# Router logits of two token tiles in one run of products with the router's columns standing, turned back by two transposes

**Profile.** How to read it: one execution, slowest core, us unless ns; L and a number is a source line. 1 busy time by engine, 2 the same in 40 slices (tenths; PEclk the granted TensorE clock), 3 DMA queues, 4 the chain that set the end, 5 groups by cost and what they waited for, 6 DMA issues and landing times.

```text
span 1711.7 us, 20220 instructions
## 1 busy us (share of the span) xinstructions
PE 1624.6 (95%) x7870; PEld 1350.8 (79%) x7870; DVE 1522.1 (89%) x1212; ACT 1037.9 (61%) x865; POOL 440.8 (26%) x225
## 2 busy tenths in 40 slices
PE   3999999998999999999999989899999999999992
PEld 3787777887788888888888869788888888888881
DVE  5898977467899999999999988899999999999997
ACT  7521113225777777777777634587777777777762
POOL 2122222223235332222322100014523232222310
PEclk9899999998999999999999999899999999999996
DMA  9799643306999999999999875399999999999986
GB/s 353 229 351 350 238 153 114 153 37 238 408 351 384 383 385 387 387 384 379 384 391 389 324 290 224 118 341 375 386 380 390 383 387 387 379 387 388 382 314 259
DMA packets 130906, 552.89 MB, mean 323 GB/s; under 512 B 28357, under 2 KB 47329, under 8 KB 81657
## 3 DMA queue, kind: packets, MB, share of 16 engines
q1 hardware_dynamic: 97514, 503.30, 77.2%
q0 software_dynamic: 18432, 33.60, 5.2%
q10 hardware_dynamic: 14864, 14.69, 2.5%
HBM read 534.69 MB, written 50.37 MB: 342 GB/s over the span
## 4 chain that ended last, share of the span: by engine, by line
PE 89%; DVE 6%; ACT 3%; DMA 2%; issue 1%; POOL 0%; SPq 0%; DVEq 0%; ACTq 0%
PE ps L1983 13%; PE ps L1986 13%; PE ps L1990 13%; PE ps L2000 7%; PE ps L2003 7%; PE ps L2007 6%; PE ps L1825 3%; PE ps L1826 3%; PE ps L1827 3%; PE ps L1777 3%; PE ps L2033 2%; PE ps L1955 2%; PE ps L1957 1%; PE ps L2133 1%; PE ps L1956 1%; PE ps L1858 1%
## 5 line engine op out<-in xcount | busy, mean ns | idle before, releaser
L1582 DVE TENSOR_TENSOR unit_low<-unit,unit_high 128x2048 fp32r<-128x2048 f32 x384 | 856.8, 2288 | 5.1 <-ACT unit_high L1060 5.1
L1060 ACT ACTIVATE unit_high<-unit 128x2048 fp32r<-128x2048 f32 x384 | 735.5, 1915 | 60.6 <-DMA unit<-in_moe_w_up_dram 21.5
L838 POOL DMA_INDIRECT expert_rows<-y_out,assignment x64 | 224.8, 3513 | 780.4 <-DVE y_out L1611 757.3
L1983 PE MATMUL ps<-unit_high,block_columns_high 128*128 128x512 f32 x1024 | 280.6, 396 | 4.5 <-ACT block_columns_high L982 4.5
L1990 PE MATMUL ps<-unit_high,block_columns_low 128*128 128x512 f32 x1024 | 274.4, 390 | 0.7 <-DVE block_columns_low L1587 0.7
L1986 PE MATMUL ps<-unit_low,block_columns_high 128*128 128x512 f32 x1024 | 274.5, 390 | 0.1
L1986 PEld LDWEIGHTS ps<-unit_low,block_columns_high 128*128 128x128 f32 x1024 | 192.2, 188 | 41.6 <-DVE unit_low L1582 0.5
L1990 PEld LDWEIGHTS ps<-unit_high,block_columns_low 128*128 128x128 f32 x1024 | 192.1, 188 | 41.4 <-DVE block_columns_low L1587 1.2
L1983 PEld LDWEIGHTS ps<-unit_high,block_columns_high 128*128 128x128 f32 x1024 | 188.1, 189 | 40.9 <-ACT block_columns_high L982 5.4
L2000 PE MATMUL ps<-unit_high,act_columns_high 128*128 128x512 f32 x512 | 143.3, 402 | 1.8 <-ACT act_columns_high L1079 1.8
L1079 ACT ACTIVATE act_columns_high<-ps 128x512 fp32r<-128x512 f32 x64 | 38.3, 599 | 172.3 <-PE ps L2033 172.3
(11 more groups left out here) (247 smaller groups left out, 1959.9 us busy)
## 6 DMA issues: line engine op xcount, KB each, us to landing
unit<-in_moe_w_gate_dram SPq DMA_DIRECT2D x128, 1024.0 KB, 7.8
unit<-in_moe_w_up_dram SPq DMA_DIRECT2D x128, 1024.0 KB, 7.4
unit<-in_moe_w_down_dram SPq DMA_DIRECT2D x128, 1024.0 KB, 8.4
cond_w<-in_w_ada_dram SPq DMA_DIRECT2D x80, 512.0 KB, 5.9
y_in<-expert_rows SPq DMA_DIRECT2D x16, 1024.0 KB, 7.1
x_rows<-in_x_dram SPq DMA_DIRECT2D x8, 1024.0 KB, 9.8
cond_w<-in_w_ada_dram SPq DMA_DIRECT2D x8, 1024.0 KB, 11.0
in_w<-in_w_in_even_dram ACTq DMA_DIRECT2D x12, 512.0 KB, 9.5
```

The source lines that it names most:

```text
L838: g.indirect_dma_start(out=y_dram[l], out_offset=bass.IndirectOffsetOnAxis(ap=index, axis=0), in_=src[:, :], in_offset=None, bounds_check= ...
L1060: a.activation(high[k][:, :], raw[i % SLOTS][:, :], ACT.Copy).then_inc(unit_high, 1)
L1582: v.tensor_tensor(low[i % SLOTS][:, :], raw[i % SLOTS][:, :], high[k][:, :].bitcast(F32), ALU.subtract)\
L1983: mm(dst, xT_hi[:, q, :], high[k][:, cols], start=q == 0, stop=False)
```

**Timings so far.**

| | us |
|---|---|
| time, median of 3 runs | 1716.66 (1715.85 to 1716.78) |
| span of the profiled execution | 1711.7 |
| TensorE busy in it | 1624.6 (95%) |
| VectorE busy | 1522.1 (89%) |
| ScalarE busy | 1037.9 (61%) |
| TensorE's share of the chain that ended last | 89% |
| the logits' products, layer 0: first to last start | 310.3 to about 400 |
| the logits' products, layer 1: first to last start | 1022.1 to 1083.4 |

**Task.**

```python
        x = x + g_m * y                                   # after the mixer
        h = rmsnorm(x, norm_ffn_g[l]) * (1 + sc_f) + sh_f
        y = hier_moe(h, w_group_router[l], b_group_router[l], w_expert_router[l], ...)
        x = x + g_f * y

def hier_moe(...):
    g_logits = (hf @ w_gr + b_gr).astype(jnp.float32)
    g_prob = jax.nn.softmax(g_logits, axis=-1)
    g_sel = jnp.argmax(g_logits, axis=-1).astype(jnp.int32)
    e_logits = (hf @ w_er + b_er).astype(jnp.float32).reshape(t_tok, N_GROUPS, EXPERTS_PER_GROUP)
    e_logits = e_logits[rows, g_sel]
    top_v, top_i = lax.top_k(e_logits, TOP_K)
    ...
    y = routed_experts(hf, expert_id, gate, w_gate, w_up, w_down)
```

**Change tried.** For tiles 0 to 3 of each layer, `entry_logits` is replaced by two new steps. `pair_logits` takes two tiles at once: the 36 router columns of a slab stand, and 256 token columns of the two tiles move, 8 products in f32, which leave the logits as 36 rows of 256 tokens in PSUM. ScalarE copies these to SBUF (`pair_columns`), and `pair_rows` turns them back with two transposes, one for each tile. Tiles 4 to 7 keep `entry_logits`. In layer 0 a pair's products stand where the second tile's logits stood (tiles k = 2 and 4), and its transposes in the middle of the next tile; in layer 1 the products stand in the iterations t = 3 and 5 and the transposes in t = 4 and 6, so that t = 2 has neither. The two column buffers of the tiles become halves of one tile, and the places of the logits in their PSUM bank change (`logit_at`). Some semaphores of the program's start are merged; these lines are cut below.

```diff
-        hTt = [at(f"h_tile_columns{s}", [P, KD, P], Z0 + (8 + 4 * s) * KB) for s in range(2)]
+        hT_pair = at("h_pair_columns", [P, KD, 2 * P], Z0 + 8 * KB)
+        hTt = [hT_pair[:, :, s * P:(s + 1) * P] for s in range(2)]
+        PAIRS = ((0, 1), (2, 3))
...
+        pair_T = [at("pair_logits0", [P, 2 * P], SD), take[1]("pair_logits1", [P, 2 * P])]
...
+        PAIR = PL[0:NR, 0:2 * P]
+
+        def logit_at(l, t):
+
+            last = PARTS[l][-1][0]
+            return (t - last) * NR if t >= last else 2 * P + t * NR
...
             def entry_columns(l, t, half=None):
                 n = l * NT + t
                 act.wait_ge(n_T, columns_done(l, t, half or 0))
-                if n >= 2:
+                if t in (0, 1) and l:
+                    act.wait_ge(logit_done, NT)
+                elif t in (2, 3):
+                    act.wait_ge(pair_done, l * len(PAIRS) + 1)
+                elif t in (4, 5):
+                    act.wait_ge(pair_done, l * len(PAIRS) + 2)
+                elif t >= 6:
                     act.wait_ge(logit_done, n - 1)
...
+            def pair_columns(l, i):
+
+                act.wait_ge(pair_done, l * len(PAIRS) + i + 1)
+                if l == 0:
+                    act.wait_ge(ya_ready, NT)
+                if i:
+                    act.wait_ge(logit_done, l * NT + PAIRS[i - 1][1] + 1)
+                a.activation(pair_T[l][0:NR, :], PAIR, ACT.Copy).then_inc(pair_kept, 1)
...
                 if k + 1 < NT:
                     tile_high(k + 1)
+                if k in (3, 5):
+                    pair_columns(0, k // 2 - 1)
...
+                if k in (4, 6):
+                    pair_columns(1, k // 2 - 2)
                 if 0 <= k - 2:
                     entry_squares(1, k - 2)
                     entry_columns(1, k - 2)
...
-                v.tensor_tensor(lg, PL[:, t0 * NR:t1 * NR].rearrange("p (t r) -> p t r", r=NR),
+                at0 = logit_at(l, t0)
+                v.tensor_tensor(lg, PL[:, at0:at0 + n * NR].rearrange("p (t r) -> p t r", r=NR),
...
-                    last = mm(PL[:, t * NR:(t + 1) * NR], hTt[t % 2][:, k, :], r_w[l][:, k, :],
+                    last = mm(PL[:, logit_at(l, t):logit_at(l, t) + NR], hTt[t % 2][:, k, :], r_w[l][:, k, :],
                               start=k == 0, stop=k == KD - 1)
                 last.then_inc(logit_done, 1)
+
+            def pair_logits(l, i):
+                pe.wait_ge(n_T_kept, columns_done(l, PAIRS[i][1]))
+                for k in range(KD):
+                    last = mm(PAIR, r_w[l][:, k, :], hT_pair[:, k, :], start=k == 0, stop=k == KD - 1)
+                last.then_inc(pair_done, 1)
+
+            def pair_rows(l, i):
+                pe.wait_ge(pair_kept, l * len(PAIRS) + i + 1)
+                for j, t in enumerate(PAIRS[i]):
+                    nc.tensor.transpose(PL[:, logit_at(l, t):logit_at(l, t) + NR], pair_T[l][0:NR, j * P:(j + 1) * P],
+                                        ident[0:NR, 0:NR]).then_inc(logit_done, 1)
...
-                    if 0 < k < NT - 1 and i == KD + 6:
+                    if k in (2, 4) and i == KD + 6:
+                        pair_logits(0, k // 2 - 1)
+                    if k in (3, 5) and i == KD:
+                        pair_rows(0, k // 2 - 1)
+                    if 4 < k < NT - 1 and i == KD + 6:
                         entry_logits(0, k - 1)
...
                 last.then_inc(pool_T, 1)
-                if t >= 2:
+                if t in (3, 5):
+                    pair_logits(1, t // 2 - 1)
+                if t in (4, 6):
+                    pair_rows(1, t // 2 - 2)
+                if t >= 6:
                     entry_logits(1, t - 2)
                 pe.wait_ge(pool_kept, t + 1)
```

More of the change, by code:

```diff
@@ L403, in hybrid_trunk @@
         consts = sem("consts")
-        made_ready, pool_scaled = sem("made_ready"), sem("pool_scaled")
+        made_ready, start_rstd = sem("made_ready"), sem("rstd_then_pool_w")
         dve_chain, act_chain, pool_chain = sem("dve_chain"), sem("act_chain"), sem("pool_chain")
-        vec_T, vec_ready, c_exp_ready = sem("vec_T"), sem("vec_ready"), sem("c_exp_ready")
+        start_T, start_columns, start_act = sem("start_T"), sem("start_columns"), sem("start_act")
         acc_init = sem("acc_init")
@@ L411, in hybrid_trunk @@
         acc_ready, part_summed = sem("acc_ready"), sem("part_summed")
-        mod_cols0, mod_ready0 = sem("mod_cols0"), sem("mod_ready0")
         row_out, row_stored = sem("row_out"), sem("row_stored")
-        x_ss, x_rstd, x_normed = sem("x_ss"), sem("x_rstd"), sem("x_normed")
+        x_normed = sem("x_normed")
         x_T, x_T_kept = sem("x_T"), sem("x_T_kept")
@@ L434, in hybrid_trunk @@
         router_prepared, logits_kept = sem("router_prepared"), sem("logits_kept")
+        pair_done, pair_kept = sem("pair_done"), sem("pair_kept")
         exp_in_ready, exp_ready = sem("exp_in_ready"), sem("exp_ready")
@@ L907, in _ @@
             act.dma_start(c_rows[C4:C2, 0:64], c[0].rearrange("(g r) -> g r", r=64)).then_inc(c_rows_loaded, 16)
-            act.wait_ge(vec_ready, 1)
-            a.activation(c_e[:, 0:NC], vc, ACT.Exp, scale=-1.0).then_inc(c_exp_ready, 1)
+            act.wait_ge(start_columns, 1)
+            a.activation(c_e[:, 0:NC], vc, ACT.Exp, scale=-1.0).then_inc(start_act, 1)
             act.wait_ge(consts, 1)
@@ L915, in _ @@
                 ch.link(a.activation(hT[:, t, :], xr[:, t, :], ACT.Square, accum_out=ss[:, X_IN, t:t + 1]))
-            root(X_IN, 0, NT).then_inc(x_ss, 1)
-            act.wait_ge(x_rstd, 1)
+            root(X_IN, 0, NT).then_inc(start_act, 1)
+            act.wait_ge(start_rstd, 1)
             for t in range(NT):
@@ L932, in _ @@
             piece_high(0)
-            act.wait_ge(mod_ready0, 1)
+            act.wait_ge(start_columns, 2)
             for half in range(2):
@@ L1183, in _ @@
                                         axis=AX.X, op=ALU.add))
-            dve.wait_ge(vec_T, 1)
-            v.tensor_copy(vec[:, 0:NVEC], PM[:, 0:NVEC]).then_inc(vec_ready, 1)
-            dve.wait_ge(c_exp_ready, 1)
+            dve.wait_ge(start_T, 1)
+            v.tensor_copy(vec[:, 0:NVEC], PM[:, 0:NVEC]).then_inc(start_columns, 1)
+            dve.wait_ge(start_act, 1)
             ch.link(v.tensor_scalar(c_e[:, 0:NC], c_e[:, 0:NC], 1.0, None, ALU.add))
@@ L1194, in _ @@
                     if j == 0 and q == 1:
-                        dve.wait_ge(x_ss, 1)
-                        v.reciprocal(rstd[:, X_IN, :], sd[:, X_IN, :]).then_inc(x_rstd, 1)
+                        dve.wait_ge(start_act, 2)
+                        v.reciprocal(rstd[:, X_IN, :], sd[:, X_IN, :]).then_inc(start_rstd, 1)
                     dve.wait_ge(cond0_loaded[q], 16 * j + (16 if q else 32))
@@ L1209, in _ @@
             piece_low(0)
-            dve.wait_ge(mod_cols0, 1)
+            dve.wait_ge(start_T, 2)
             ch.link(v.tensor_copy(mod_c[:, :, :], PM[:, 0:2 * KD].rearrange("p (m k) -> p m k", k=KD)))
@@ L1213, in _ @@
                                            op0=ALU.add, op1=ALU.mult))
-            v.sem_inc(mod_ready0, 1)
+            v.sem_inc(start_columns, 1)
             dve.wait_ge(x_T_kept, NT)
@@ L1618, in pool_columns @@
                                 bc(grow[0][:, :].rearrange("p (g n) -> p g n", n=PD).unsqueeze(2), [P, PG, 2, PD]),
-                                ALU.mult).then_inc(pool_scaled, 1)
+                                ALU.mult).then_inc(start_rstd, 1)
             def add_rows(l, t):
@@ L1782, in _ @@
             pe.wait_ge(c_spread, 2)
-            nc.tensor.transpose(PM[:, 0:NVEC], vec_rows[0:NVEC, :], ident[0:NVEC, 0:NVEC]).then_inc(vec_T, 1)
+            nc.tensor.transpose(PM[:, 0:NVEC], vec_rows[0:NVEC, :], ident[0:NVEC, 0:NVEC]).then_inc(start_T, 1)
             for t in range(NT):
@@ L1795, in to_columns @@
                 return last
-            pe.wait_ge(vec_ready, 1)
+            pe.wait_ge(start_columns, 1)
             for m in range(2):
@@ L1800, in _ @@
                 last = to_columns(m, acc0[:, m * D:(m + 1) * D])
-            last.then_inc(mod_cols0, 1)
+            last.then_inc(start_T, 1)
             def sum_quad(n):
@@ L1832, in _ @@
             pe.wait_ge(x_T_kept, NT)
-            pe.wait_ge(mod_ready0, 1)
+            pe.wait_ge(start_columns, 2)
             for u in range(2 * PIECES):
@@ L2107, in _ @@
             pe.wait_ge(made_ready, 2)
-            pe.wait_ge(pool_scaled, 1)
+            pe.wait_ge(start_rstd, 2)
             for t in range(NT):
```

**Estimate beforehand.** TensorE was taken to set the pace in both layers where the change acts. Layer 0's +0.5 us and layer 1's about +2.8 us were put together as +3.2 us, 1719.9 us, range 1717.3 to 1722.3.

**Outcome.** The kernel needs nearly the same time, 0.23% more.

| | before | after |
|---|---|---|
| time, median of 9 runs each, us | 1716.78 | 1721.73 |
| ratio of the times, 95% interval | | 1.0023 (1.0013 to 1.0032) |
| span of the profiled execution, us | 1711.7 | 1715.2 |
| TensorE busy in it, us | 1624.6 | 1627.4 |

The change makes the kernel slower by 0.23%: about 3.9 us, by the interval 2.2 to 5.5 us. (The ratio is taken over the runs of both kernels; the two medians alone lie 4.95 us apart.) The forecast was 1719.9 us, +3.2.

What follows compares the result with a forecast made beforehand.

Steps and rivals of the forecast that it cites:

- The price of a pair: Both layers, TensorE: a pair's 16 passes cost about 3.5 us, against 3.42 to 3.60 us for two tiles apart.
- the other side: Rival: 256-column passes at twice the rate, pair 1.8 us, time 1712 us; chance of faster by over 0.2%: 0.08.
- Layer 0: forecast +0.5 us: Layer 0: two pairs at about equal price plus four transposes, +0.5 us; nothing else moves there.
- a pair's transposes with the switch: Two added transposes per pair on TensorE, estimated at 0.25 us with the switch.
- Layer 1: forecast +2.8 us: Layer 1: lost cover of ScalarE's copy, longer pair runs and added transposes, about +2.8 us in sum.
- -1.0 + 3.4 + 0.5: Layer 1: 0.5 us gained in each of t = 2, 4; 1.7 longer in each of t = 3, 5; transposes 0.5.
- the forecast 0.5: Layer 1: the transposes of t = 4 and 6 add 0.5 us.
- "cold" start: Layer 1, t = 2 and 4: products after the bared wait start cold, 1.99 us instead of 1.81.
- The bared wait: Layer 1, t = 2 and 4: without logits as cover, TensorE waits 1.11 us for ScalarE's copy of the pooled columns.
- It reaches the end: Layer 1's loss reaches the end, since VectorE waits for TensorE after the sixth tile before picking the experts.

**Why the prediction was right.**

The main cause: the turned product costs the same time as the two products that it replaces. Two tiles' logits with the token columns standing held TensorE for 3.59 us, one run with the 36 router columns standing and 256 token columns moving for 3.57 us, measured in two kernels in the same place of the same stage, both at the full granted clock. With no gain there, what stands around the pair is pure loss: +1.2 us in layer 0 and +3.1 us in layer 1 (a stage is counted to tile 7's transposes, in layer 0 from the mixer's last spatial products, in layer 1 from tile 1's products of 256 columns), and the kernel took 1.0023 (1.0013 to 1.0032) times as long. The forecast had this mechanism, with 3.2 us in all. The measured loss is about 3.9 us (2.2 to 5.5).

- **The price of a pair.** The forecast said 3.5 us, from the rate of other f32 products with 256 moving columns (1.81 us for 8 passes). Twice 1.81 is 3.62, and the forecast gives no reason for the lower figure. It was 3.57. The two orders have the same length. With 128 columns standing and 36 moving, the 16 passes took 1.71 us, 107 ns each. The Trainium skill, "TensorE: Matmul & The Clock Gate", section "LDWEIGHTS (loading the stationary operand)", has the load take the columns that stand, divided by 1.2 GHz: by that an estimated 107 ns for 128 columns, and the trace agrees. With 256 columns moving, a pass took 3.57 / 16 = 223 ns with 36 columns standing, and two tiles share it; layer 1's own f32 products took 1.73 to 1.81 us for 8 passes, 216 to 226 ns each, with 128 standing. So with 256 columns moving the number that stands made next to no difference. The Trainium skill, on the same page, section "Back-to-back issue gap", gives for a product by itself at the full clock the columns that move divided by 2.4 GHz plus 2.5 ns, an estimated 109 ns for 256 columns. By that a pair would be half as long, which comes to the 1712 us that the forecast named as the other side. The measurement decides: f32 here took twice that.
- **Layer 0: forecast +0.5 us, measured +1.19.** This was the mis-sized term. Each pair lost 0.6 us: 0.2 in the products (3.57, and 0.20 more in the first mixer product behind them, against twice 1.71 + 0.08) and 0.44 for the transposes. These take only 0.24 themselves, but the first mixer product behind them then holds the chain for 0.43 us instead of 0.23. The forecast had 0.25 us for a pair's transposes with the switch, and nothing for the run itself.
- **Layer 1: forecast +2.8 us, measured +3.10.** The forecast's terms, -1.0 + 3.4 + 0.5, add up to +2.9, not 2.8. From one tile's transposes to the next TensorE took 9.69 us per tile before. After, it took 9.19 (t = 2, without logits), 11.58 (t = 3, with the pair), 9.19, 11.58 and 10.03 (t = 6, with the second pair's transposes): -0.5 + 1.9 - 0.5 + 1.9 + 0.3. TensorE's timeline gives the starts, two before the change (L1770), then five after it, from t = 2 on (L1800):

```profile
1016.04 1.04 PE L1770 MATMUL ps<-ident,x_rows 128*128 128x128 f32 x8
1025.73 1.04 PE L1770 MATMUL ps<-ident,x_rows 128*128 128x128 f32 x8
...
1023.93 1.04 PE L1800 MATMUL ps<-ident,x_rows 128*128 128x128 f32 x8
1035.51 1.04 PE L1800 MATMUL ps<-ident,x_rows 128*128 128x128 f32 x8
1044.70 1.04 PE L1800 MATMUL ps<-ident,x_rows 128*128 128x128 f32 x8
1056.28 1.04 PE L1800 MATMUL ps<-ident,x_rows 128*128 128x128 f32 x8
1066.31 1.04 PE L1800 MATMUL ps<-ident,x_rows 128*128 128x128 f32 x8
```

The transposes of t = 4 were free, inside the wait for the copy, so layer 1's transposes cost 0.3 us and not the forecast 0.5. In t = 3 and 5 the pair cost 0.2 us more than forecast each time: 0.07 in its run and 0.11 in the products behind it (1.92 us instead of 1.81). These errors partly cancel, so that the layer's total comes closer than its terms: that much is luck. The forecast's "cold" start behind a wait (1.99 us instead of 1.81) is there in size, but it is not the clock: the granted clock was 1.00 through it.
- **The bared wait is what the place costs.** With no pairs, but the single tiles' logits moved to the pairs' places, the layer 1 stage was 67.3 us at the full clock against 64.7 before, so 2.6 of the 3.1 us come from the place alone. With the pairs kept in layer 1 and a tile's transposes moved into the two waits, it was 66.1 us at the full clock against 67.8.
- **It reaches the end.** VectorE waited for TensorE behind tile 6 before (0.94 us) and after (1.29 us). With pairs in layer 1 alone the kernel took 1.0019 (1.0009 to 1.0029) times as long. With pairs in layer 0 alone the ratio was 1.0006 (0.9997 to 1.0015), which the runs don't resolve; there the stage time, 98.9 us against 97.7, is the evidence, and that this 1.2 us reaches the end is not shown.

What stays open: with the single tiles at the pairs' places the whole time rose by 0.30% (0.20 to 0.41), more than its stage at the full clock explains. Its trace has half-clock stretches in that stage that cost 5.0 us, which may be this order's or chance. Open too is whether the pairs lengthen the stretch from layer 1's last transposes to its experts' first products: single traces have 24.1 to 25.2 us with pairs in layer 1 and 23.2 to 23.9 without.

**What to carry to other kernels.**

Before turning a product round, price both orders from rows. Here 128 columns standing and 36 moving took 107 ns a pass for one tile, 36 standing and 256 moving took 223 ns a pass for two, so the two orders cost the same. A product that fills the wait for another engine's copy is worth its place as much as its length: lump two such products and one wait is bared, so move something else (a transpose) into the wait with them. Where single executions differ by some microseconds, compare stage by stage between fixed points, and take out the stretches in which the granted clock differs.

**What the runs showed of the hardware that was not expected.**

In layer 1's pool stage the granted clock fell to half, 1.2 GHz, in four of the six executions that were traced. With pairs in layer 1 only, this came in the iteration t = 0, where 16 passes over 256 columns took 5.41 us instead of 3.72, behind a wait of 2.39 us that all six have there; with pairs in layer 0 only it came there too (5.39 us). In three executions it came from tile 1's products on, inside the stage times above: with pairs in layer 0 only, with single tiles at the pairs' places (no pairs), and with pairs in layer 1 and their waits covered. A stretch cost 1.7 us, and a longer one 3.3. In the kernel with single tiles at the pairs' places TensorE had worked from 1024.0 to 1033.8 us without a pause (9.80 of 9.80 us busy, clock 1.00), after a last wait of 1.11 us, and the next 4.4 us show 0.61. Neither the trace before nor the trace after the change has such a stretch in that stage, and over all runs the mean clock is the same with the change as without it (0.9783 and 0.9778). What brings the clock down there is not shown.
